# A mixture-of-experts step: the tail's gate weights loaded in two halves during the double passes, its small operands into other buffers

### What does this kernel compute?

```python
x = x + mixed @ w_o
x = x + _moe(_rmsnorm(x, g_ffn), w_r, b_r, w_gate, b_gate, w_up, b_up, w_down, b_down)
x = x + (p_i @ w_ple_proj) * jax.nn.sigmoid(_rmsnorm(x, g_ple) @ w_ple_gate)
...
y_prompt = _rmsnorm(xp, g_final)
y_sample = _rmsnorm(xs, g_final)
```

### Which lines change?

`w_ple_gate` is loaded into `early` in two halves of 2 MB. Each half is issued by SyncE during a double pass, after the loads of the next item's up pieces and before the wait for the double pass's first down piece. Before, it was one load into ring slots 0 and 1, issued between the loads of the expert rows of tile 0 and tile 1. The small operands of the tail (`prow`, `gfin`, `wproj`) and two results (`ple`, `pT`) move from `early` to ring slots 0 and 1; so their loads now wait for the last item's piece 0 to have been used. SyncE's loop over the items is split into three around the two double passes.

```diff
-        wple = ring[:, 0:2, :].rearrange("p b n -> p (b n)").rearrange("p (c n) -> p c n", c=DC)
-        late = early[:, :, :].rearrange("p b n -> p (b n)")
-        ple = late[:, 0:NT * D].rearrange("p (t n) -> p t n", t=NT)
-        wproj = late[:, 3072:5120].rearrange("p (c n) -> p c n", c=2)
-        pT = late[:, 5120:5760].rearrange("p (c n) -> p c n", c=2)
-        prow = late[:, 5760:6528].rearrange("p (t n) -> p t n", t=NT)
-        gfin = late[:, 6528:7552]
+        wple = early[:, :, :].rearrange("p b n -> p (b n)").rearrange("p (c n) -> p c n", c=DC)
+        wproj = ring[:, 0, 0:2048].rearrange("p (c n) -> p c n", c=2)
+        prow = ring[:, 0, 2048:2816].rearrange("p (t n) -> p t n", t=NT)
+        gfin = ring[:, 0, 2816:3840]
+        ple = ring[:, 1, 0:NT * D].rearrange("p (t n) -> p t n", t=NT)
+        pT = ring[:, 1, 3072:3712].rearrange("p (c n) -> p c n", c=2)
...
-            with sp.Fori(1, NE - 3) as j:
-                e = loaded((j, 1))
+            def load_around(i, between=None):
+
+                e = loaded(item(i, 1))
                 for s in range(2, PPI):
-                    wait_used((j, 0), s)
+                    if s == 4 and between is not None:
+                        sp.dma_start(wple[:, between * 4:between * 4 + 4, :],
+                                     w_gate_rows[:, between * 4:between * 4 + 4, :]).then_inc(tail_in[0], 16)
+                    wait_used(i, s)
                     load(e, s)
-                e = loaded((j, 2))
+                e = loaded(item(i, 2))
                 for s in range(2):
-                    wait_used((j, 1), s)
+                    wait_used(item(i, 1), s)
                     load(e, s)
+
+            w_gate_rows = A["w_ple_gate"][0].rearrange("(c p) n -> p c n", p=P)
+            with sp.Fori(1, DOUBLES[0]) as j:
+                load_around((j, 0))
+            load_around((None, DOUBLES[0]), 0)
+            with sp.Fori(DOUBLES[0] + 1, DOUBLES[1]) as j:
+                load_around((j, 0))
+            load_around((None, DOUBLES[1]), 1)
+            with sp.Fori(DOUBLES[1] + 1, NE - 3) as j:
+                load_around((j, 0))
...
-            sp.wait_ge(ahead[1], 16)
-            wait_used(SECOND, 1)
+            wait_used((nl, 0), 0)
             sp.dma_start(prow[:, 0:2, :], A["p_prompt"][0, 0].rearrange("(t p) n -> p t n", p=P)).then_inc(tail_in[2], 16)
...
-            wait_used((nl, 0), 1)
...
-                if t == 0:
-                    sp.dma_start(wple, A["w_ple_gate"][0].rearrange("(c p) n -> p c n", p=P)).then_inc(tail_in[0], 16)
...
-                    pe.wait_ge(tail_in[0], 16)
+                    pe.wait_ge(tail_in[0], 32)
```

### Where does the old version spend its time?

How to read it: one execution, slowest core, us unless ns; L and a number is a source line. 1 busy time by engine, 2 the same in 40 slices (tenths; PEclk the granted TensorE clock), 3 DMA queues, 4 the chain that set the end, 5 groups by cost and what they waited for, 6 DMA issues and landing times.

```text
span 1318.2 us, 15815 instructions
## 1 busy us (share of the span) xinstructions
PE 1206.3 (92%) x5925; PEld 500.8 (38%) x5925; DVE 313.2 (24%) x880; ACT 180.5 (14%) x416; POOL 75.7 (6%) x143
## 2 busy tenths in 40 slices
PE   5999978989999999999899889999988989988866
PEld 4665656443333333333333333333323333333322
DVE  2343555252211211111111111211111111111253
ACT  2223333010100000000100000010000010000122
POOL 6000011000000000000000000000000000000000
PEclk9999986979999999999999999999999999999988
DMA  9551155379999988999999999979999999999761
GB/s 292 195 160 32 52 193 201 131 285 375 404 429 427 430 358 371 428 431 427 428 429 429 428 426 429 419 317 428 428 428 428 428 428 430 428 427 427 287 234 40
DMA packets 63940, 453.83 MB, mean 344 GB/s; under 512 B 9089, under 2 KB 26089, under 8 KB 39333
## 3 DMA queue, kind: packets, MB, share of 16 engines
q1 hardware_dynamic: 57712, 442.26, 81.6%
q0 software_dynamic: 4128, 10.78, 2.2%
q10 hardware_dynamic: 2068, 0.37, 0.2%
HBM read 444.16 MB, written 14.47 MB: 348 GB/s over the span
## 4 chain that ended last, share of the span: by engine, by line
PE 55%; DMA 39%; DVE 2%; ACT 2%; issue 1%; SPq 1%; POOL 0%; ACTq 0%; POOLq 0%; DVEq 0%
PE ps L813 51%; DMA ring<-in_w_up 37%; DMA ring<-expert_rows 1%; PE ps L825 1%; PE ps L1072 1%; SPq L477 1%; ACT area L732 1%; DVE X L1643 0%; DMA X<-in_x_sample 0%; PE ps L922 0%; PE ps L924 0%; ACT H L615 0%; PE ps L953 0%; DVE area L1279 0%; ACT ring L665 0%
## 5 line engine op out<-in xcount | busy, mean ns | idle before, releaser
L813 PE MATMUL ps<-ring,area 128*64 128x512 f32 x3232 | 722.9, 596 | 58.3 <-DMA ring<-in_w_up 46.3
L813 PEld LDWEIGHTS ps<-ring,area 128*64 128x64 f32 x3232 | 224.4, 137 | 509.8 <-issue 397.9
L813 PE MATMUL ps<-ring,hT 128*128 128x512 f32 (+2 forms) x320 | 111.3, 571 | 6.0 <-DMA ring<-in_w_ple_gate 4.6
L1508 DVE TENSOR_SCALAR area<-ps 128x512 f32<-128x512 f32 x32 | 22.1, 692 | 367.6 <-PE ps L813 367.6
L813 PE MATMUL ps<-H,area 128*64 128x512 f32 (+1 forms) x420 | 103.4, 610 | 1.1 <-DVE area L1483 1.1
L586 POOL DMA_INDIRECT expert_rows<-area,rowi x34 | 33.1, 974 | 939.9 <-ACT area L737 939.9
L813 PE MATMUL ps<-area 128*64 128x1 f32 (+7 forms) x756 | 80.8, 292 | 1.7 <-issue 1.2
L1514 DVE TENSOR_SCALAR area<-ps 128x512 f32<-128x512 f32 x34 | 23.5, 691 | 239.1 <-PE ps L813 230.0
L813 PE MATMUL ps<-hT,ring 128*128 128x320 f32 x256 | 75.3, 450 | 0.0
L813 PEld LDWEIGHTS ps<-ring,hT 128*128 128x128 f32 (+1 forms) x320 | 46.8, 175 | 65.2 <-issue 60.6
L722 ACT ACTIVATE area<-ps 128x512 f32<-128x512 f32 x35 | 20.9, 597 | 338.8 <-PE ps L813 338.8
(11 more groups left out here) (216 smaller groups left out, 572.8 us busy)
## 6 DMA issues: line engine op xcount, KB each, us to landing
ring<-in_w_up SPq DMA_DIRECT2D x64, 2048.0 KB, 25.8
ring<-in_w_down SPq DMA_DIRECT2D x64, 2048.0 KB, 22.3
ring<-in_w_gate SPq DMA_DIRECT2D x62, 2048.0 KB, 24.4
ring<-in_w_in SPq DMA_DIRECT2D x16, 512.0 KB, 8.4
ring<-in_w_in SPq DMA_DIRECT2D x2, 2048.0 KB, 9.7
ring<-in_w_o SPq DMA_DIRECT2D x2, 2048.0 KB, 15.3
early<-in_w_gate SPq DMA_DIRECT2D x2, 2048.0 KB, 19.1
ring<-expert_rows SPq DMA_DIRECT2D x8, 512.0 KB, 11.4
```

Source lines behind the costliest of these rows:

```text
L813: return T.matmul(out, lhsT, rhs, start=first, stop=last)
L1508: V.tensor_scalar(gate, ps[:, b, :], LIMIT, None, ALU.min).then_inc(g_sb, 1)
```

### How fast was the old version?

| | |
|---|---|
| median of 3 runs | 1316.58 us (1314.81 to 1317.4) |
| profiled execution, its own time | 1320.0 us |
| its span in the trace | 1318.2 us |
| PE busy | 1206.3 us (92%) |
| DVE, ACT busy | 313.2 us, 180.5 us |
| transfers by queue q1 | 442.26 MB, 81.6% of 16 engines |
| chain that ended last | PE 55%, DMA 39% (`ring<-in_w_up` 37%) |
| load of `w_ple_gate` | 4096 KB, 16.7 us from issue to landing |
| load of `w_ple_proj` | 1024 KB, 26.4 us from issue to landing |

### What was predicted before the run?

The prediction took transfers to bound the experts and TensorE the tail from 1262 us to its end; the moved load was free and the tail's terms, 2.4 + 1.75 + 0.85 = 5.0 us, went. It forecast 1311.8 us, range 1309.0 to 1314.6.

### Faster or slower?

About level: a run takes 0.32% less time than it did.

The changed kernel takes 1313.65 us (median of 20 runs, 1310.18 to 1316.54) against 1317.43 us (median of 20, 1313.96 to 1322.3): ratio 0.9968, 95% interval 0.9958 to 0.9977. It is faster by 3.8 us, the difference of the medians. The profiled executions are 1312.3 us (span) after and 1318.2 us before, 5.9 us apart.

A forecast was written before the change was run, and what follows sets the result against it.

The forecast's parts named there:

- The double passes take the halves for nothing: Two double passes, TensorE the limit: about 7.5 us of transfers free in each, a 2 MB half needs some 4.9 us.
- the strongest case against: Double passes: the halves do not fit the gaps, 4 MB delay the transfer-bound experts by 9.8 us; about 1321.5 us.
- 2.4 us (start of tile 0's product): Tail: from tile 0 transposed by ScalarE at 1262.0 us to its gate product at 1264.43 us; this 2.4 us goes.
- 1.75 us and 0.85 us (waits for tile 1 and for its evacuation by ScalarE): Tail: tile 1's late rows made its transposes wait 1.75 us and the next product 0.85 us; both waits go.
- the sum of tile 1's rows at 1258.7 us: Tail: without 4 MB, about 9.8 us of transfer, tile 1 is combined from about 1258.7 us on.
- ScalarE's evacuation of tile 1 at about 1274 us: Tail: ScalarE reaches tile 1's evacuation at about 1274 us, before TensorE is through tile 0.
- Its caution that the clock might rise no sooner: Tail, tile 0's product partly at low clock: if the clock rises no sooner, about 1.2 us of gain are lost.
- The small operands cost nothing: Before the tail: queued some 4 us later, still behind weights in flight until about 1236 us, at no cost.

### Why was the prediction right, and where its sizes were off?

**The main cause.** The kernel is faster because 4 MB of gate weights left the tail's transfer queue, in which they stood ahead of the expert rows of the second and third tile of tokens (tiles 1 and 2). Then TensorE has neither to wait for the weights nor for tile 1, and the stretch from the last down product to the end of TensorE's work shrinks from 64.8 to 58.9 us. With that load alone put back in the tail, and all else as changed, it is 64.7 us and the time 1317.93 us, ratio 1.0003 to the kernel before.

**The double passes take the halves for nothing: right.** The prediction read 7.5 us of idle transfers in each of the two passes, which serve two groups of tokens with one expert's weights, and put 4.9 us into it. In the ten microseconds that hold the gap the transfer engines' share rose from 0.22 to 0.70 in the first pass and from 0.25 to 0.76 in the second. The first load of expert weights behind the half is issued at 497.66 us, where it was 497.63 us, and the last wait for up weights begins at 1200.50 us, where it was 1200.45 us. With the halves in items of the transfer-bound stage the kernel took 1323.71 us, 10 us more, each half prolonging one wait for up weights from 25.9 to about 31.1 us. That is the size of the strongest case against in the prediction (halves that do not fit, 9.8 us of delay, 1321.5 us); the double passes did not meet its condition. The gap is finite: with 4 MB read in each double pass the experts came 2.3 us later, and the kernel took 1316.28 us.

**The tail: the direction, the cause and the terms were right, the sum was short in the trace.** The prediction added 2.4 us (start of tile 0's product), 1.75 us and 0.85 us (waits for tile 1 and for its evacuation by ScalarE) to 5.0 us. Its steps came out: it put the sum of tile 1's rows at 1258.7 us and ScalarE's evacuation of tile 1 at about 1274 us, and they began at 1258.61 and 1273.42 us. The two traces differ by 5.9 us in the tail: the start came 2.3 us sooner (1264.43 to 1262.15 us) and both waits went (2.6 us); the first half of tile 0's product took 9.38 us in place of 9.89 (0.5 us), and the groups behind it lie closer together without the waits (0.5 us). The prediction took this first half for the whole product (9.89 us, 7.13 at the full clock); its sum does not use that. Its caution that the clock might rise no sooner was not needed: it rose sooner as well. The granted clock of the kernel before was at its lower level, 1.2 GHz (0.50), from 1262 to 1270 us:

```profile
1258.00:1262.00 4.00, 1.09 (x8) 0.86 (x8) 0.64 (x1) 2.17 (x8) 0.00 (x0) 0.73 1.02 412
1262.00:1266.00 4.00, 1.57 (x2) 0.84 (x3) 0.39 (x1) 0.01 (x1) 0.00 (x0) 0.50 1.03 410
1266.00:1270.00 4.00, 4.00 (x6) 1.66 (x5) 3.46 (x3) 0.00 (x0) 0.00 (x0) 0.50 1.04 344
1270.00:1274.00 4.00, 4.00 (x10) 1.54 (x9) 1.28 (x1) 0.83 (x1) 0.00 (x0) 0.99 0.79 163
```

In the changed kernel:

```profile
1258.00:1262.00 4.00, 1.09 (x8) 0.85 (x8) 3.93 (x4) 2.12 (x8) 0.00 (x0) 0.74 1.06 256
1262.00:1266.00 4.00, 3.85 (x5) 1.81 (x6) 1.84 (x3) 1.20 (x3) 0.74 (x2) 0.50 0.32 65
1266.00:1270.00 4.00, 4.00 (x9) 1.65 (x9) 3.93 (x4) 0.00 (x0) 0.00 (x0) 0.91 0.00 0
```

The Trainium skill (TensorE: Matmul & The Clock Gate, section "Part 1: The HAM clock gate") says that the low clock is the default and that activity of the engine releases it. The traces agree: the clock fell at about 1260 us in both kernels, when TensorE had been idle since about 1254.9 us but for the 1.09 us of tile 0's transposes, and rose during the product: at about 1266.7 us (from 0.91 over 1266 to 1270 us) where TensorE began at 1262.15 us, and at about 1270 us where it began at 1264.43 us.

**The three terms are not three gains.** The sum of the prediction holds for the change as a whole; its terms cannot be had one by one. With the weights early but as much traffic as before ahead of tile 1's rows the kernel took 1320.40 us, 0.27% more than before: TensorE started 2.3 us sooner and waited 5.57 us for tile 1. The wait for the weights had stood in front of a wait for tile 1 that takes its place. Another order of the same loads does not help either: with the weights behind all rows the kernel took 1325.93 us, and TensorE waited 16.56 us for the weights, which then came 34.4 us after the last down product (22.5 before). No run has the rows early and the weights when they came before, so what the rows' part would bring alone is not shown. Half of the bytes is enough for the whole gain: with 2 MB moved and 2 MB left between the rows the tail stretch is 58.9 us and the ratio to the kernel before 0.9957 (0.9944 to 0.9971). So by these runs the gain hangs on a threshold, the arrival of tile 1 before TensorE is through the first half of tile 0's product, and the 9.8 us of transfer that left the tail are more than was needed.

**The time.** 1311.8 us was predicted and 1313.65 us measured, inside the range of 1309.0 to 1314.6. The forecast was made on a median of 1316.58 us for the kernel before, a gain of 4.8 us; beside the changed kernel it took 1317.43 us. The measured gain, 3.8 us (3.0 to 5.5 by the interval of the ratio), is smaller than the 5.9 us of the pair of traces. The sum of 5.0 us lies between the two, so that the two times come this close is no test of its terms. The traces show one source of spread ahead of the tail that no kernel touched: the first wait of the transfer-bound stage began at 404.8 to 409.0 us in eight profiled executions, but at 408.36 and 408.44 us in those of before and after. The tail stretch itself repeated within 0.2 us among the kernels with the same loads in the tail. Whether the rest of the difference between 3.8 and 5.9 us is this spread or something that single traces miss is not settled.

**The small operands cost nothing: right.** These are the small inputs of the tail, whose buffers moved. Their loads now wait for the last item's first piece (the last of them is issued at 1217.74 us, was 1214.62 us) and are queued behind expert weights, as before; the transposes of the first of them (`prow`) start at 1242.01 us, where it was 1241.95 us.

The order in the queue carries the gain in the tail. The Trainium skill (DMA: Bandwidth & Descriptors, section "Queues, rings and completion order") says that descriptors are consumed in the order of their ring, while completion is not strictly in order. As to the order the traces agree: with the 4 MB of weights queued ahead of tile 1's rows, the last of these rows came into its sum at 1271.86 us, 29.9 us after the last down product, and with 2 MB ahead of them 23.5 us after it.

### What carries over to other kernels?

When a load must leave a busy place, look for a stretch where the compute engine is the limit and the buffers are full, and measure the gap of the transfer engines there: here 2 MB were free in a gap of 7.5 us and cost 5.2 us in a stage where the transfers are the limit. In a tail where one wait hides another, price them together: take from the queue what brings the later of the two below the engine's own work. Here half of the move gave the whole gain.

### What did the runs show of the hardware?

Loads that write 64 partitions ran at about half the rate with all transfer engines busy. With the weights queued behind all rows, the stretches in which the rows of tile 2 (64 partitions, 1 MB) were under way read 278 and 225 GB/s at a share of 1.05 and 1.02, and 409 GB/s right behind them; from 1258 to 1262 us the four slices of 1 us read 209, 205, 221 and 193 GB/s. The Trainium skill (SBUF — State Buffer, section "Door 1: The DMA port swizzle") says that partitions 0 to 63 reach 8 of the 16 ports, with 196 GB/s for 1 MiB and about 218 GB/s at most. The mean of the four slices, 207 GB/s, agrees with it. That the rows of tile 2 fill exactly these slices is inferred from the order of the loads.

In a wait of 5.57 us of TensorE in the middle of the tail the granted clock fell to 0.50, and the transposes behind it took 1.97 us in place of 1.09 us. Behind the wait of 1.75 us in the kernel before the clock read 1.00 from 1274 to 1278 us, and they took 1.09 us.
